# HGRN2 layer on eight cores: order of the first forget matmuls, of the x moves and of TensorE's fillers

### What is the reference?

```python
mod = silu(c) @ ada_w + ada_b                     # shift, scale, gate, twice
h = rmsnorm(x, pre_mix_g) * (1 + sc1) + sh1
q, fz, i, g = split(h @ hgrn_w_in)
f = lb + (1 - lb) * sigmoid(fz)                   # forget gate, all tokens seen
o = recurrence(silu(q), 1 - f, i, log f)          # S = f*S + k v ; o = q S
y = (rmsnorm(o) * silu(g)) @ hgrn_w_out
x = x + g1 * rmsnorm(y, post_mix_g)
h = rmsnorm(x, pre_ffn_g) * (1 + sc2) + sh2
a, b = split(causal_dwconv(h @ ffn_w_up))
x = x + g2 * rmsnorm((silu(a) * b) @ ffn_w_down, post_ffn_g)
```

### What was edited?

Four edits. The first halves of k-tile 0 are multiplied for all four heads before any second half, with a wait for the PSUM pairs to be free. There are 2 fillers between the later transposes where there were 5, and 13 behind the last where there were 10. Tile 3 of x is moved by VectorE and tile 4 by ScalarE (it was the other way round), and VectorE's and ScalarE's orders around the moves change. Six fillers stand ahead of the transposes of x1, behind the first layer half.

```diff
-        MOVED_BY_ACT = (3, 5, 6, 7)
+        MOVED_BY_ACT = (4, 5, 6, 7)
-        WARM, BETWEEN = 10, 5
+        WARM, BETWEEN = 13, 2
+        IDLE_BANK = 1
...
             for i in range(1, NT - 1):
                 square_x(i)
-            move_x(3)
             square_x(NT - 1)
-            move_x(5)
-            move_x(6)
+            for i in (4, 5, 6):
+                move_x(i)
             first_split_hi()
...
             ve.tensor_tensor(cond[:, :], pair(0), cond[:, :], ALU.mult).then_inc(cond_made, 1)
+            move_x(0)
             normalise_x(1)
-            move_x(0)
             normalise_x(2)
-            move_x(1)
-            normalise_x(3)
-            move_x(2)
-            normalise_x(4)
             ve.wait_ge(vec_in, 16)
             link(ve.tensor_scalar(scale1_bias[:, :], ...
             ve.tensor_tensor(scale1_bias[:, :], ...
+            normalise_x(3)
+            move_x(1)
+            move_x(2)
+            normalise_x(4)
             normalise_x(5)
-            move_x(4)
+            move_x(3)
             normalise_x(6)
...
                 if u == 0:
                     pe.wait_ge(first_lo, 1)
+                    for i in (i for i in range(NT) if X_PAIR[i] == F_BANKS[h]):
+                        pe.wait_ge(*x_free(i))
...
-            for h in range(START_HEADS):
-                start_tile(0, h)
-                start_tile(1, h)
-            for u in range(2, len(UNITS)):
+            for u in range(len(UNITS)):
                 for h in range(START_HEADS):
                     start_tile(u, h)
...
+            keep_busy(IDLE_BANK, 6)
             turn_x1(0)
             mean_x1(0)
             turn_x1(1)
```

### What did one profiled run look like?

How to read it: one execution, slowest core, us unless ns; L and a number is a source line. 1 busy time by engine, 2 the same in 40 slices (tenths; PEclk the granted TensorE clock), 3 DMA queues, 4 the chain that set the end, 5 groups by cost and what they waited for, 6 DMA issues and landing times.

```text
span 410.2 us, 6969 instructions; the slowest of 8 cores (406.2 to 410.2 us)
## 1 busy us (share of the span) xinstructions
PE 393.5 (96%) x2758; PEld 345.6 (84%) x2758; DVE 269.2 (66%) x537; ACT 157.3 (38%) x253; POOL 47.4 (12%) x106
## 2 busy tenths in 40 slices
PE   5888999999999999999999999999899999999994
PEld 2787888888888888899787888999699999999992
DVE  1789961788556498753357652282789777777775
ACT  5678780443215102232100131422475444444442
POOL 1553427000220211000000200000000000000000
PEclk9998999999999999999999999999999999999998
DMA  7999960920678845579201622999359999999901
GB/s 202 316 328 341 295 225 1 273 86 0 205 210 251 264 128 174 166 247 269 90 2 53 198 60 99 284 330 340 130 155 329 333 342 338 305 334 340 338 12 52
DMA packets 24083, 86.60 MB, mean 211 GB/s; under 512 B 2673, under 2 KB 2801, under 8 KB 24050
## 3 DMA queue, kind: packets, MB, share of 16 engines
q1 hardware_dynamic: 19442, 69.37, 52.3%
q0 software_dynamic: 4608, 16.78, 13.0%
HBM read 85.62 MB, written 0.52 MB: 210 GB/s over the span
## 4 chain that ended last, share of the span: by engine, by line
PE 50%; issue 42%; ACT 2%; DMA 2%; DVE 2%; POOL 0%; DVEq 0%; POOLq 0%; SPq 0%; ACTq 0%
PE ps L1318 22%; PE ps L1355 17%; PE ps L1406 4%; PE ps L1293 3%; PE ps L1377 2%; DMA x_sb<-x 1%; DMA ada_raw<-ada 1%; PE ps L1435 1%; PE ps L1309 1%; DVE ada_raw L879 1%; ACT hT L587 1%; PE ps L1423 0%; ACT h_f L606 0%; DVE x_sb L888 0%; ACT L616 0%
## 5 line engine op out<-in xcount | busy, mean ns | idle before, releaser
L1355 PE MATMUL ps<-w_split,hT 128*128 128x512 f32 x384 | 94.0, 396 | 0.0
L1318 PE MATMUL ps<-hT,w_split 128*128 128x512 f32 x384 | 91.0, 397 | 2.4 <-DVE hT L917 2.4
L1318 PEld LDWEIGHTS ps<-hT,w_split 128*128 128x128 f32 x384 | 72.6, 191 | 18.2 <-DVE hT L917 3.0
L1355 PEld LDWEIGHTS ps<-w_split,hT 128*128 128x128 f32 x384 | 70.3, 188 | 14.0
L1611 PEld LDWEIGHTS ps<-h,ffn_w 128*128 128x128 f32 x672 | 78.3, 190 | 1.5
L1611 PE MATMUL ps<-h,ffn_w 128*128 128x130 f32 x672 | 78.5, 275 | 0.0
L879 DVE SCALAR_TENSOR_TENSOR ada_raw<-ada_raw,cond 128x1024 f32<-128x1024 f32 x32 | 38.4, 1222 | 13.2 <-DMA ada_raw<-ada 13.1
L1621 PE MATMUL ps<-wd_split,act_split 128*128 128x512 f32 x132 | 35.4, 407 | 0.0
L546 POOL DMA_DIRECT2D ada_raw<-ada x32 | 17.2, 536 | 132.8 <-DVE ada_raw L879 132.8
L815 ACT ACTIVATE conv<-ps,vec 128x128 f32<-128x128 f32 x42 | 18.7, 455 | 33.1 <-PE ps L1611 33.1
L1406 PE MATMUL ps<-h_own,raw 128*128 128x130 f32 x256 | 30.6, 276 | 0.0
(11 more groups left out here) (181 smaller groups left out, 465.0 us busy)
## 6 DMA issues: line engine op xcount, KB each, us to landing
ffn_w<-w_up SPq DMA_DIRECT2D x44, 512.0 KB, 16.9
ada_raw<-ada POOLq DMA_DIRECT2D x32, 512.0 KB, 5.5
ffn_w<-w_down SPq DMA_DIRECT2D x22, 512.0 KB, 18.1
ada_first<-ada SPq DMA_DIRECT2D x16, 512.0 KB, 11.8
x_sb<-x SPq DMA_DIRECT2D x8, 512.0 KB, 9.5
raw<-w_i SPq DMA_DIRECT2D x8, 512.0 KB, 7.2
raw<-w_q SPq DMA_DIRECT2D x8, 512.0 KB, 4.6
raw<-w_g SPq DMA_DIRECT2D x8, 512.0 KB, 6.7
```

What stands on the lines that cost most here:

```text
L1318: last = pe.matmul(ps[:, 2 * F_BANKS[h] + half, :], w_split[:, s, a, k * P:(k + 1) * P], hT[:, b, k, half * BANK:(half + 1) * BANK], start ...
L1355: last = pe.matmul(ps[:, bank, :], hT[:, a, k, tile * P:(tile + 1) * P], w_split[:, s, b, at_k:at_k + HALF * P], start=(k == 0 and m == 0) ...
```

### What were the times without the change?

| | before |
|---|---|
| median of 3 runs | 413.18 us (412.12 to 431.75) |
| profiled execution: own time | 411.95 us |
| its span (slowest core, 7) | 410.2 us |
| spans of cores 0 to 7 | 407.4, 409.4, 407.6, 406.2, 406.8, 408.2, 408.9, 410.2 us |
| mean granted clock of cores 0 to 7 | 0.997, 0.993, 0.998, 0.997, 0.997, 0.996, 0.992, 0.993 |
| PE busy, share of the span | 393.5 us, 96% |
| DVE, ACT, POOL busy | 66%, 38%, 12% |
| chain that ended last, by engine | PE 50%, issue 42%, others 2% or less each |

### What happened to the run time?

New time over old: 0.9945, so faster.

The changed kernel took 410.0 us (median of 8 runs, 409.27 to 411.76); the kernel before, measured beside it, 412.84 us. The ratio is 0.9945, interval 0.9928 to 0.9963: 0.55% or 2.3 us less. The forecast was 410.9 us, range 408.8 to 413.4.

The account below looks back on a forecast made before the run. TensorE was taken to bound the kernel from the first forget matmul to the end (96% busy). 413.2 - 0.6 (earlier feed) - 1.8 (clock) + 0.1 (late fillers) = 410.9 us, range 408.8 to 413.4.

Parts of the forecast that it names:

- 0.6 us from an earlier feed: First stage, full-clock core: gains only what the ScalarE and VectorE feed itself comes earlier, estimated 0.6 us kept.
- 1.8 us from TensorE's clock: Behind the broken start: cores 1, 6 and 7 fall to 0.50, costing about 1.8 us each; 12 matmuls in a row mostly prevent it.
- 0.1 us lost to late fillers: Later break of 1.39 us: six fillers, 12 passes, take 1.4 us; nothing gained, 0.1 us lost.
- That the feed binds there once the work has moved: At k-tile 3 on a full-clock core: the feed by ScalarE and VectorE binds, its split ending at 46.9 us.
- The step that failed: First stage: 1.5 to 1.9 us of work moves forward, mostly not kept, as TensorE wants k-tile 3 at about 46.9 us.
- The 26 warm-up passes: Ahead of the first forget matmul: the passes end before the first half is ready; no time was assigned.

### Why was the prediction right, and where a step of it failed?

The changed kernel took 410.0 us against 412.84 us measured beside it (ratio 0.9945, interval 0.9928 to 0.9963); 410.9 us had been predicted, as 0.6 us from an earlier feed, 1.8 us from TensorE's clock and 0.1 us lost to late fillers.

**The main cause** is the order of the first forget matmuls. Done alone on the kernel before it gave a ratio of 0.9948, the whole gain within the interval. The moves of x and the changed fillers add nothing measurable to it. The order works in two ways.

*The clock, by the ratios more than half.* Before, TensorE did 3 matmuls and then stood for 1.53 us waiting for the second half of k-tile 0. In 66 of 120 core executions the mean clock was lowered, and on the three such cores of the profile it was 0.50 for some 3 to 3.5 us just behind that wait. A fallen core took 47.1 us from its first forget matmul to its first value matmul, the others 45.5 us. The time is that of the slowest of eight cores, and in 14 of 15 executions that was a fallen one. With six fillers in the wait and no real work moved, 0 of 64 fell and the ratio was 0.9969: 1.3 us. The prediction's step, that a row of matmuls without a break would take away most of the fall, was right, and its 1.8 us was too large: the fall costs a core 1.6 us in this stage, and with it gone the slowest core is another one, so the metric gets 1.3.

The Trainium skill (TensorE: Matmul & The Clock Gate, part 1, "What's actually happening") says that the clock of TensorE has two levels, is released by its activity, and that the monitor runs freely and doesn't start with the kernel, so that the same program meets it in different phases. The traces fit: 1.00 and 0.50 are the levels seen at the fall, and the same broken start came with a lowered clock in 66 core executions of 120 and without one in 54. That phase decides which is not shown by a run.

*Moved work, the rest.* The nine matmuls that moved into the wait are 2 us of work, of which a full-clock core whose conditioning weights are not late keeps about 0.6: 44.9 us from first forget to first value matmul against 45.5. Then TensorE stands before the split of k-tile 3, VectorE's last step in the feed of that k-tile. That the feed binds there once the work has moved was forecast, and it is so. After the change all eight cores reach the first value matmul 27.4 us behind the end of that split; before it was 27.6 to 28.0 us on full-clock cores. With one more VectorE product of 1.2 us ahead of that split, a full-clock core with the new order got its split and its first value matmul 1.1 us later. With the old order the split came 1.1 and 1.4 us later on two full-clock cores and the first value matmul 0.9 and 0.8 us later: the slack took the rest. This is read from one profile of each; the time of the whole kernel with the delay was not measured under comparable clocks. On the whole kernel moved work comes to about 0.9 us, the order's ratio of 0.9948 against 0.9969 with fillers alone, a difference about as large as its uncertainty; in the mean span of cores that had not fallen it is 0.7 us.

**The step that failed** is the one that left moved work nothing: "Most of that is not kept. On a full-clock core TensorE wants k-tile 3 at about 31.91 + 69 x 0.217 = 46.9 us", just when its split ends. The matmul was sized too short. 0.217 us was 46 matmuls counted in a window of 10.00 us, and such a count takes in those that only touch an edge. From start to start, 189 matmuls on core 0 took 73.76 - 30.76 = 43.0 us, 0.2275 us each, or 44 in 10 us. With 69 of those TensorE wanted k-tile 3 on that core at 30.76 + 15.7 = 46.5 us, and its split ended at 45.72: 0.7 us of slack by this estimate. The distance to the first value matmul gives 0.6 us there and 0.2 to 0.6 us on the five full-clock cores, and that slack is what the order can keep.

**The 0.6 us for an earlier feed** isn't borne out on top of the new order. The prediction gave it to the x moves and what they do for the feed. They do bring the first forget matmul forward, from 28.37 to 27.62 us in the mean of eight cores here, and from 28.4 to 27.9 us over four profiles with the old moves and four with the new. With the order put back and only the moves and the fillers among the transposes new, cores were 0.5 us shorter, fallen or not (408.98 us against 409.45, 407.13 against 407.62), but the ratio was 0.9997 (0.9973 to 1.002), so a gain of up to 1.1 us on the slowest core is neither shown nor excluded. On top of the new order the same edits add nothing that was measured: 0.9945 against 0.9948, and a mean span of the cores that had not fallen of 407.04 us against 407.13.

Why they add nothing there was not tested; the traces point at the weights. In the profile after, the slowest core is one whose conditioning weights came late: VectorE waited 0.96 us for a transfer, ahead of the split of k-tile 2, which ended at 41.62 us, and that of k-tile 3 follows 5.5 us later. On six cores of that profile the split of k-tile 2 ended over 6.0 us behind that of k-tile 1, where 5.75 us is the least; with the order alone it was three cores, and three in the kernel before.

**The sum came out by luck.** Forecast were 0.6 us of earlier feed, 1.8 us of clock and 0.1 us of loss. The runs show about 1.3 us of clock, about 0.9 us of moved work, for which the forecast had nothing, nothing measured from the feed on top of these, and no loss: errors of opposite sign that cancel.

**The late fillers** ahead of x1's transposes show neither gain nor cost in the profiles, where 0.1 us of loss was predicted: 1.40 us from the gain matmuls to x1's first transpose with them and 1.39 without, at a clock of 1.00 on all eight cores either way. Without them one execution could be compared, 409.85 us.

**The 26 warm-up passes** end before the first half is ready, as predicted: 0.3 to 1.1 us of idle time is left behind them.

### What carries over to other kernels?

Where the metric is the slowest of several cores, look at every core: a pause of 1.5 us behind three matmuls came with 1.6 us more of lowered clock on about half of the cores, and it could be filled with work or with fillers. If real work fills a wait, follow the feed to the next places where it is slack, here three k-tiles later, before the moved work is booked as gain. Size a matmul from start to start over many, not from a count in a window: 5% on 69 matmuls, 0.7 us, was the slack that decided here.

### What did the hardware show?

- A matmul of 512 columns in these float32 rounds took 0.2275 us from start to start at a granted clock of 1.00, over 189 in a row with all eight cores at work. The Trainium skill (TensorE: Matmul & The Clock Gate, "Wait — 56ns, not 53.3ns?") has 215.7 ns for back-to-back matmuls of 512 columns at full clock. The measurement is 5% longer and decides; the cause of the difference was not looked for.
- The new pauses of 0.5 us ahead of k-tile 1 and up to 1.35 us ahead of k-tile 2 came behind 24 matmuls in a row, and the clock stayed at 1.00 there on all cores of the profiled execution. The pause of 1.53 us behind which the clock fell stood behind 3 matmuls and, on the three cores that fell in the profile, another 0.84 to 0.85 us of idle time; with fillers that left 0.2 us of the pause, 0 of 64 core executions fell.
- One core fell with the new order too, in the profile with the order alone: it had been idle for 1.90 us ahead of its first forget matmul, and its granted clock fell about 1 us behind that, with no pause of TensorE's in between. With an unbroken start the fall is rare, 2 of 64 core executions after the change and 2 of 48 with the order alone, but not excluded.
